# Three edits in one kernel: order of the first loads, near levels of the recurrence as 32x32 blocks, shared expert weights on another queue

## The diff under test

It has three parts.

In the projection the first weight block moves from ScalarE's queue to SyncE's, behind the first token tile and three small tables. TensorE waits for the identity alone, VectorE's first wait is for two tables, tile 1 is loaded, scaled and transposed later, behind the first job, and the table that only the experts use is awaited much later.

In the recurrence the six near slots become, for each head, four products of 32x32 blocks on the diagonal, written to four strips of 32 partitions of PSUM, packed to 32 columns a head. The masks and the tile that VectorE copies into (near) shrink to the same form, 128 elements a partition instead of 512. ScalarE copies near into the diagonal blocks of M, four copies a tile, and copies qT beside kT for slot 0.

In the experts the loads of the shared expert's weights are issued by ScalarE, at points of its own order of work.

```diff
@@ projection
             load_x(0)
-            load_x(1)
-                sp.dma_start(T.eye[:, :], A.c_eye).then_inc(s_const, 16)
+                sp.dma_start(T.eye[:, :], A.c_eye).then_inc(s_eye, 16)
                 sp.dma_start(T.wmixT[:, :], ...).then_inc(s_const, 16)
                 sp.dma_start(lbl[:, :, :], ...).then_inc(s_const, 16)
-                sp.dma_start(T.wnT[:, :], ...).then_inc(s_const, 16)
+                load_w(0)
+                load_x(1)
+                sp.dma_start(T.wnT[:, :], ...).then_inc(s_keep, 16)
 # TensorE
-            pe.wait_ge(s_const, 64)
+            pe.wait_ge(s_eye, 16)
             turn(0)
-            turn(1)
...
                 last.then_inc(s_job, 1)
+                if j == 0:
+                    turn(1)
 # ScalarE
-            for u in range(2):
-                act.dma_start(wslot[u][:, :, :], ...).then_inc(w_in[u], 16)
             norm(0)
+            norm(1)
             act.wait_ge(s_vec, 2)
             act.activation(T.lb[:, :], T.lb[:, :], ACT.Exp).then_inc(s_vec, 1)
-            norm(1)
 # VectorE
-            dve.wait_ge(s_const, 64)
-            dve.tensor_tensor(T.lb[:, :], ...)
-            scale(0)
-            scale(1)
-            store(0)
+            scale(0)
+            dve.wait_ge(s_const, 32)
+            store(0)
+            dve.tensor_tensor(T.lb[:, :], ...)
+            scale(1)
@@ recurrence, ScalarE
-                act.copy(kc[:, :], T.kT[:, i, :]).then_inc(s_kc, 1)
+                act.copy(kc[:, 0, :], T.kT[:, i, :])
+                act.copy(kc[:, 1, :], T.qT[:, i, :]).then_inc(s_kc, 1)
+            def diagonal():
+                for q in range(P // STRIP):
+                    r = slice(STRIP * q, STRIP * (q + 1))
+                    last = act.copy(heads(M[r, :])[:, :, r], near[r, :, :])
+                return last
             def far_levels(i):
                 act.wait_ge(s_m, i * MD + MD)
-                act.wait_ge(s_lv, i * NL + NL - 1)
                 if later(i, 1):
                     act.wait_ge(s_o, i)
+                diagonal()
+                act.wait_ge(s_lv, i * NL + NL - 1)
 # VectorE
-                dve.copy_predicated(heads(M[:, :]), masks[...].to_broadcast([P, H, P]),
-                                    heads(lv[slot % 2][:, :]))
+                dve.copy_predicated(near[:, :, :], masks[...].to_broadcast([P, H, STRIP]),
+                                    lv[slot % 2][:, 0:H * STRIP].rearrange("p (h n) -> p h n", h=H))
 # TensorE, for each head h of a slot
-                        if slot == 0:
-                            last = pe.matmul(lv[0][:, c], kc[:, c], T.qT[:, i, c], start=True, stop=True)
-                        else:
+                        if slot >= MD:
+                            c = slice(h * P, (h + 1) * P)
                             e = qk[:, (slot - 1) % 2, c]
                             last = pe.matmul(lv[slot % 2][:, c], e, e, start=True, stop=True)
+                            continue
+                        for q in range(P // STRIP):
+                            c = slice(h * P + STRIP * q, h * P + STRIP * (q + 1))
+                            out = lv[slot % 2][STRIP * q:STRIP * (q + 1), h * STRIP:(h + 1) * STRIP]
+                            if slot == 0:
+                                last = pe.matmul(out, kc[:, 0, c], kc[:, 1, c], start=True, stop=True)
+                            else:
+                                e = qk[:, (slot - 1) % 2, c]
+                                last = pe.matmul(out, e, e, start=True, stop=True)
@@ experts: taken from SyncE's loop (gate fg, up fu, down fd), put into ScalarE's
+                if j == 1 and 3 * g + 3 < UNITS:
+                    act.dma_start(T.fg[(g + 1) % 2][:, :, :], ...)
                 if here(u - 1):
                     act.wait_ge(s_hp, u)
                     ...
                     act.copy(hT[:, :], ps[6][:, :]).then_inc(s_hc, 1)
+                    if j == 2 and u + 1 < UNITS:
+                        act.wait_ge(s_u, u + 1)
+                        act.dma_start(T.fu[:, :, :], ...)
+                    if j == 0 and u < UNITS:
+                        act.wait_ge(s_d, u)
+                        act.dma_start(T.fd[:, :, :], ...)
                     product(u - 1)
```

More of the change, by code:

```diff
@@ L147, in project @@
         s_const = T.s_const
+        s_eye = m.sem("s_eye")
         s_keep = m.sem("s_keep")
@@ L186, in project @@
         hfs = [j for j, x in enumerate(jobs) if x[1] == "hf"]
-        T.used = [s_vec, s_keep, s_rstd, s_xs, s_xt, s_xn, s_job, s_exp, s_f, s_kin, s_ln, s_save, s_tb, s_rv, s_vd] + x_in + w_in + s_free
+        T.used = [s_eye, s_vec, s_keep, s_rstd, s_xs, s_xt, s_xn, s_job, s_exp, s_f, s_kin, s_ln, s_save, s_tb, s_rv, s_vd] + x_in + w_in + s_free
         block = ctx.enter_context(nc.Block())
@@ L211, in _ @@
             load_x(0)
-            load_x(1)
             with nc.allow_non_contiguous_dma(reason="short vectors"):
-                sp.dma_start(T.eye[:, :], A.c_eye).then_inc(s_const, 16)
+                sp.dma_start(T.eye[:, :], A.c_eye).then_inc(s_eye, 16)
                 sp.dma_start(T.wmixT[:, :], A.w_norm_mix[0].rearrange("(k p) -> p k", p=P)).then_inc(s_const, 16)
                 sp.dma_start(lbl[:, :, :], A.hgrn_lower_bounds.rearrange("l (h p) -> p l h", p=P)).then_inc(s_const, 16)
-                sp.dma_start(T.wnT[:, :], A.w_norm_ffn[0].rearrange("(p k) -> p k", k=KC)).then_inc(s_const, 16)
+                load_w(0)
+                load_x(1)
+                sp.dma_start(T.wnT[:, :], A.w_norm_ffn[0].rearrange("(p k) -> p k", k=KC)).then_inc(s_keep, 16)
             sp.dma_start(keep[:, :, :], A.c_keep.rearrange("k p n -> p k n")).then_inc(s_keep, 16)
@@ L315, in log_f @@
                 act.drain()
-            for u in range(2):
-                act.dma_start(wslot[u][:, :, :],
-                              A.w_in[0].rearrange("(k p) n -> p k n", p=P)[:, KC // 2 * u:KC // 2 * (u + 1), C_HV:C_HV + 512]
-                              ).then_inc(w_in[u], 16)
             act.preload_act_table_set("natural_log_exp_and_others")
@@ L439, in _ @@
             dve.wait_ge(s_ln, len(hfs))
-            dve.wait_ge(s_keep, 16)
+            dve.wait_ge(s_keep, 32)
             for t in range(NT):
@@ L460, in recur @@
         qk = m.sb("qk", [P, 2, HW])
-        kc = m.sb("kc", [P, HW])
+        kc = m.sb("kc", [P, 2, HW])
         tick = m.sb("tick", [P, 1])
@@ L468, in recur @@
         ebl = m.sb("ebl", [P, 2, H])
-        masks = m.sb("masks", [P, LEVELS + 1, P], U8)
+        masks = m.sb("masks", [P, LEVELS + 1, STRIP], U8)
+        near = m.sb("near", [P, H, STRIP])
         gain = m.sb("gain", [P, P])
@@ L756, in tile @@
                     mixed(i - 1)
+                    act.wait_ge(s_m, i * MD + SLEVELS + 1)
+                    diagonal().then_inc(s_ma, 1)
                     output_gate(i)
@@ L778, in _ @@
             dve.memset(M[:, :], 0.0)
+            dve.memset(near[:, :, :], 0.0)
             dve.drain()
@@ L782, in _ @@
             dve.wait_ge(s_const, RCONST)
-            dve.tensor_copy(masks[:, :, :].rearrange("p (a l) n -> p a (l n)", a=2), dd[:, :, :])
+            staged = dd[:, :, :].rearrange("p a (l n) -> p (a l) n", n=P)
+            for q in range(P // STRIP):
+                r = slice(STRIP * q, STRIP * (q + 1))
+                dve.tensor_copy(masks[r, :, :], staged[r, :, r])
             dve.drain()
@@ L814, in near_level @@
                 dve.memset(tick[:, :], 0.0)
-                dve.copy_predicated(heads(M[:, :]), masks[:, LEVELS if slot == 0 else slot - 1, :].unsqueeze(1).to_broadcast([P, H, P]),
-                                    heads(lv[slot % 2][:, :]))
+                dve.copy_predicated(near[:, :, :], masks[:, LEVELS if slot == 0 else slot - 1, :].unsqueeze(1).to_broadcast([P, H, STRIP]),
+                                    lv[slot % 2][:, 0:H * STRIP].rearrange("p (h n) -> p h n", h=H))
                 dve.drain().then_inc(s_m, 1)
@@ L950, in tile @@
                     for h in range(H):
-                        c = slice(h * P, (h + 1) * P)
-                        if slot == 0:
-                            last = pe.matmul(lv[0][:, c], kc[:, c], T.qT[:, i, c], start=True, stop=True)
-                        else:
+                        if slot >= MD:
+                            c = slice(h * P, (h + 1) * P)
                             e = qk[:, (slot - 1) % 2, c]
                             last = pe.matmul(lv[slot % 2][:, c], e, e, start=True, stop=True)
+                            continue
+                        for q in range(P // STRIP):
+                            c = slice(h * P + STRIP * q, h * P + STRIP * (q + 1))
[5 more added lines that the diff above has]
+                                last = pe.matmul(out, e, e, start=True, stop=True)
                     last.then_inc(s_lv, 1)
@@ L988, in streams @@
                     merge_gate(i, n, k, pss)
-                pe.wait_ge(s_m, i * MD + SLEVELS + 1)
```

(17 more changed lines are left out.)

## What the kernel has to compute

```python
def hgrn2_scan(q, k, v, logf, s0):          # per head, chunks of tokens
    ...
        b = jnp.cumsum(gc, axis=2)
        decay = jnp.exp(jnp.where(causal, b[:, :, :, None] - b[:, :, None], -jnp.inf))
        scores = jnp.einsum('bhtsk,bhsk->bhts', qc[:, :, :, None] * decay, kc)
        o = (jnp.einsum('bhts,bhsv->bhtv', scores, vc)
             + jnp.einsum('bhtk,bhkv->bhtv', qc * jnp.exp(b), state))
    ...
def run(args):                              # one expert on its tokens
    xb, e = args
    return (jax.nn.silu(xb @ wg[e]) * (xb @ wu[e])) @ wd[e]
```

## The kernel as it stood

| what | before |
|---|---|
| median of 3 runs | 1844.57 us (1842.74 to 1847.05) |
| the profiled execution, own time / span | 1849.87 / 1848.0 us |
| TensorE matmul busy | 1688.7 us, 91% of the span |
| VectorE / ScalarE / GpSimd busy | 521.5 / 471.6 / 201.5 us |
| DMA | 313.12 MB, mean 169 GB/s |
| mean granted TensorE clock | 0.958 of 2.4 GHz |

### One profiled run, no edit

The page is one execution under the profiler, slowest core; times in us unless marked ns, Lnnn a source line. Parts: engine busy times, 40 slices in busy tenths (PEclk is TensorE's granted clock), DMA queues, the critical chain, the costliest instruction groups (busy, mean ns, idle before and its releaser), DMA issues. The chain is left out here.

```text
span 1848.0 us, 23854 instructions
## 1 busy us (share of the span) xinstructions
PE 1688.7 (91%) x9155; PEld 813.8 (44%) x9155; DVE 521.5 (28%) x1166; ACT 471.6 (26%) x1101; POOL 201.5 (11%) x185
## 2 busy tenths in 40 slices
PE   7999998999997799999679999975999999999986
PEld 3445663666564355555434555442333333333321
DVE  2111301776774233333212333441211111111110
ACT  2254211444443244544200101010111111111111
POOL 0000000222222000000000000011111111112102
PEclk9999998999998899999779999987999999999998
DMA  4513102010035401010092222174899999999973
GB/s 138 162 57 103 46 0 74 32 35 28 23 100 185 146 29 57 28 57 18 17 350 100 80 92 80 51 313 171 328 387 390 407 386 394 406 373 390 404 268 72
DMA packets 83678, 313.12 MB, mean 169 GB/s; under 512 B 20264, under 2 KB 43984, under 8 KB 69984
## 3 DMA queue, kind: packets, MB, share of 16 engines
q1 hardware_dynamic: 63856, 271.29, 38.1%
q0 software_dynamic: 12560, 25.52, 5.2%
q10 hardware_dynamic: 7168, 15.01, 2.2%
HBM read 279.05 MB, written 54.20 MB: 180 GB/s over the span
## 5 line engine op out<-in xcount | busy, mean ns | idle before, releaser
L2234 PE MATMUL ps<-eu,xsT 128*32 128x512 f32 x1152 | 176.6, 613 | 12.1 <-DMA fu<-w_expert_up 12.1
L2234 PE MATMUL ps<-eg,xsT 128*32 128x512 f32 x1152 | 172.7, 602 | 4.5 <-DVE hid L2181 3.2
L2234 PE MATMUL ps<-fu,xsT 128*32 128x512 f32 x384 | 176.3, 613 | 0.0
L1511 PE MATMUL ps<-wg,xt 128*128 128x512 f32 x384 | 173.9, 600 | 0.0
L2234 PE MATMUL ps<-fg,xsT 128*32 128x512 f32 x384 | 172.3, 602 | 0.0
L2234 PE MATMUL ps<-ed,hT 128*32 128x512 f32 x1152 | 169.6, 594 | 2.5 <-ACT hT L2159 1.5
L2234 PE MATMUL ps<-fd,hT 128*32 128x512 f32 x384 | 169.3, 594 | 0.0
L2169 DVE TENSOR_TENSOR xsT<-ps,wnT 128x512 f32<-128x512 f32 x48 | 30.9, 686 | 464.2 <-PE ps L2242 464.2
L1964 PE MATMUL ps<-wb,wide 128*128 128x512 f32 x288 | 135.2, 625 | 12.8 <-DVE mg L1862 6.6
L283 PE MATMUL ps<-wbuf,wide 128*128 128x512 f32 (+1 forms) x360 | 143.8, 554 | 0.0
L1978 PE MATMUL ps<-wo,mgT 128*128 128x512 f32 x288 | 127.8, 597 | 2.8 <-DVE o_lg L1883 2.8
(11 more groups left out here) (332 smaller groups left out, 2250.5 us busy)
## 6 DMA issues: line engine op xcount, KB each, us to landing
eg<-w_expert_gate SPq DMA_DIRECT2D x23, 2048.0 KB, 18.6
eu<-w_expert_up SPq DMA_DIRECT2D x23, 2048.0 KB, 19.0
ed<-w_expert_down SPq DMA_DIRECT2D x23, 2048.0 KB, 18.9
fg<-w_expert_gate SPq DMA_DIRECT2D x8, 2048.0 KB, 22.6
fu<-w_expert_up SPq DMA_DIRECT2D x8, 2048.0 KB, 16.7
fd<-w_expert_down SPq DMA_DIRECT2D x8, 2048.0 KB, 12.2
gt<-g_dram SPq DMA_DIRECT2D x9, 1024.0 KB, 5.9
g_dram<-gb SPq DMA_DIRECT2D x9, 768.0 KB, 3.3
```

The lines of the kernel that those rows point to most:

```text
L1511: mm = pe.matmul(ps[2 + (n + j) % 2][:, :], x, wg[j][:, k, :], start=(k == 0), stop=(k == KC - 1))
L2234: last = pe.matmul(bank[c, :], rows[:, c], mine if q < 3 else other, start=start, stop=stop)
```

## A guess before measuring

The prediction took TensorE to bound the kernel at all three places. Recurrence 21, projection 4 and experts 5 us sum to 30 us, so 1844.6 us becomes about 1815 us, between 1798 and 1834.

## Timing with the edit

New time over old: 0.9885, so faster.

| what | before | after |
|---|---|---|
| median | 1843.8 us (4 runs, 1842.74 to 1847.05) | 1822.94 us (4 runs, 1821.69 to 1824.69) |
| ratio | 1 | 0.9885, 95% interval 0.9871 to 0.9900 |
| profiled execution, own time / span | 1849.87 / 1848.0 us | 1821.69 / 1819.9 us |

The account below looks back on a forecast made before the run.

Parts of the forecast that it names:

- main term: The recurrence's gain from shorter near slots, 21 us of the 30 us forecast.
- Recurrence, forecast 21 us: Recurrence: near levels as 32-column blocks in strips running side by side save 0.4 us in each of 53 near slots.
- The saving of a slot: Near slots of the recurrence: level records take 0.5 us instead of 0.89, saving 0.4 us in each of 53.
- The waits for VectorE: Recurrence: VectorE's masked copy shrinks from 512 to 128 elements, so TensorE's 15.9 us of waits stay about the same.
- Experts, forecast 5 us: Experts: an own queue cuts TensorE's 12.1 us wait for shared up weights; part returns as own-weight waits, gain 5 us.
- Projection, forecast 4 us: Projection start: without VectorE's table wait, transposes start near 7 us and first products at about 13 us, gain 4 us.
- The other side: Recurrence: 32 small records at 0.11 us each add 2.6 us per near slot, ending near 1973 us; slower given 0.04.

## Afterwards

### Why the prediction was right in sign and range, and too large in its main term

The kernel went from 1843.8 to 1822.9 us. The forecast was 1815 us, between 1798 and 1834: 30 us of gain, of which 21 us came. The cause of the gain is two parts of about equal size: the near levels of the recurrence as 32x32 blocks in strips, alone 10.8 us less, and the shared experts' weights loaded on ScalarE's queue, alone 9.8 us less; the projection's order of loads gives some 3 us more.

**Recurrence, forecast 21 us, measured 10.8 us alone (6.5 to 14.9).** This is the step that failed. That TensorE bounds the stage, that the strips run side by side, and that 32 small records take less than eight large ones was right; they took even less than the 0.5 us assumed, 0.39. Three things were missed.

- The saving of a slot was put at 0.4 us in 53 slots. It was 0.31 where TensorE did not wait: the strips took 0.39 us and the eight full records before 0.89, but the gate's products beside them grew from 1.72 to 1.91 us. A run that added one strip product to each slot of the kernel before made the slot 0.38 us longer for two records, while all 32 of the changed kernel cost 0.58 us beyond the gate's 1.72. So most of the price is fixed, by estimate 0.37 us for leaving the full array and coming back; a small product without the strip was not tried. The forecast took the pitch of records inside a run of strips and had no row on the switch.
- The waits for VectorE should stay as they were, 15.9 us; they grew to 21.5. The largest, ahead of the last slot of a tile, went from 1.2 to 1.6 us. The chain that leads to it holds ScalarE's output gate, the exponentials of the last level and two operand products of VectorE, which took 0.98 and 1.50 us beside GpSimd's work and 0.42 alone; it holds no near product. With ScalarE's output gate put behind these exponentials the wait vanished and the kernel took 1809.0 us instead of 1822.9. In one tile the six near slots gave back 2.10 us (0.93 in the first three, then 0.24, 0.43 and 0.50), this wait took 0.43 and the transposes in front 0.09: 1.58 us are left. All 8 tiles gained 14.1 us.
- In the streams' tile the five near slots should have given 2 us. They gave 0.6: with the strips alone, and with the output gate moved, the tile took 39.9 us instead of 40.5, as TensorE stood still there more often (0.8, 0.5 and 1.3 us, and only 1.0 us once before). In the profiled run of the changed kernel the tile even took 41.5 us. The same three waits stand in it, but the granted clock of the stretch behind them fell; us, busy us by engine, clock, DMA share, GB/s:

```profile
537.70:543.00 5.30, 5.30 (x12) 2.28 (x11) 0.00 (x0) 3.99 (x9) 0.81 (x1) 0.68 0.51 178
```

The four gate products in it took 5.1 us, and 3.4 us in the two other traces with the strips and in the one before, at clock 1.00. So that loss is one of this execution, and why it came there is open.

The Trainium skill, on the page "SBUF — State Buffer", section "SBUF: two separate sides", has VectorE and GpSimd share one port pair as an exclusive lock: of a VectorE instruction with two SBUF inputs and a GpSimd instruction that reads SBUF, the one that starts second waits until the first is done. The trace agrees: a VectorE product that takes 0.42 us alone started at 352.04 and ended at 353.53 us, just behind one of GpSimd's that ran from 351.53 to 353.25.

**Experts, forecast 5 us, measured 9.8 us alone.** The mechanism was right: the waits for the shared up weights fell from 12.1 to 3.1 us in the whole change, to 5.2 with the part alone. The size was put too low for two reasons. The wait was said to come back partly for the own weights; TensorE never waited for those, though the DMA engines were as busy as before (waits for the shared down weights grew from 0.9 to 2.5 us). And the forecast had no term for the clock: before, the granted clock was 0.93, 0.90 and 0.83 in stretches of 20 us at and behind the waits of up to 5.8 us, and after it was 1.00 at the same places. In the profiled pair the stage gained 15.3 us, and the shorter waits for shared weights explain 7.4 of them. Over all traces the stage took 10.9 us less in the mean (four without this part, three with it), and the waits for shared weights fell from 11.8 to 6.4 us, half of that. The rest fits the clock: cut into stretches of 5 us, the busy time times what the clock lacked of 1.00 adds up to between 3.9 and 6.1 us behind those waits in the four traces, and to nothing in the three (an estimate from these stretches).

The Trainium skill, on the page "DMA: Bandwidth & Descriptors", section "Queues, rings and completion order", says that each DMA engine takes turns between the queues that have work for it. That fits what the traces show, shared up weights landing after 15.8 us instead of 16.7 in the median and own gate weights after 20.7 instead of 18.6; ahead of the longest wait the load took 21 us, and at the same place of the changed kernel at most 15.4, issued 0.66 us after the last product on its buffer began in both. The shared down weights landed later, after 15.5 us instead of 12.2. No run here shows the turns themselves.

**Projection, forecast 4 us, measured 3.1 us alone** (0.9 to 5.4; 4.0 by the medians). The first product of the weights began at 11.9 us, 5.3 us sooner and a little before the forecast 13. The forecast left out that token tile 1 is now transposed behind the first job, which took 2 us of it back.

**The other side**, small records that do not overlap, cost 0.11 us each and make a kernel of 1973 us, did not come: 32 of them took 0.39 us.

### What to carry to other kernels

Price a switch between full products and strips of the array on its own, beside the price of a record: small blocks pay only if enough work stands between two switches. When TensorE's slots shrink, look in the trace for waits whose chain does not hold the shortened products at all: such a wait grows and eats part of the gain, here 0.4 of the 2.1 us of a tile. Moving one block in ScalarE's order removed it and took 13.9 us off, where the strips alone gave 10.8. And a load whose buffer comes free last, ahead of its use by the least time, should not stand in one queue behind loads that have time.

### What the runs showed of the hardware

- Products of 32 stationary columns, 32 moving columns and 128 rows in four strips: 32 records in 0.39 us. Beside them the full products lose 0.19 us in each slot; one strip product among full ones made a slot 0.38 us longer for two records. The estimate from both is about 0.37 us for going to the strips and back.
- Waits of TensorE had a second price. All ten waits for shared weights of 2.3 to 5.9 us (four traces without the third part) were followed by 2 us of full work at a granted clock of 0.50 to 0.79 of full speed; behind the waits for expert weights of up to 1.7 us it stayed at 1.00 in all seven traces. The same sequence does not always end alike: behind waits of 0.8, 0.5 and 1.3 us the clock was 0.68 in one trace and 1.00 in two, and behind a wait of 3.2 us in the first unit of the experts it fell in five of seven.
- With the DMA engines busy throughout, at about 400 GB/s, a second queue changed which load landed first, and not how much was moved.
